# Rotating the expert loop of a MoE kernel by half a block, with indices found three blocks ahead

## The chip, the core and the metric

The kernel runs on one core of a Trainium2 chip (trn2). The metric is the device time of one execution in microseconds (us), taken as the median of three runs. One further execution was recorded by the hardware profiler; all rows below are from that one.

The engines are named as in the profile: PE (TensorE: matmuls; PEld is its weight load), DVE (VectorE), ACT (ScalarE), POOL (GpSimd) and SP (SyncE, which here only issues transfers). Each engine runs its own program, and the programs meet only at semaphores.

## What is computed

One layer of an encoder over 1024 frames of width 1024: a mixer of four head groups, a cross-attention to a memory, and a mixture of experts. Only the last part is touched:

```python
def moe_ffn(h, router_w, router_bias, wg, wu, wd, sg, su, sd):
    ...
    # 1024 frames x TOP_K = 6 experts each, sorted by expert,
    # each expert's list padded to whole blocks of EXPERT_BLOCK = 128 rows
    def expert_block(args):
        rows, g, e = args
        xb = x_pad[rows]                                  # gather 128 frames
        hb = jax.nn.silu(xb @ wg[e]) * (xb @ wu[e])       # 1024 -> 256, gate and up
        return (hb @ wd[e]) * g[:, None]                  # 256 -> 1024, times the gate
    yb = lax.map(expert_block, (...))
    routed = jnp.zeros((t + 1, d), h.dtype).at[buf_tok].add(yb.reshape(npad, d))[:t]
```

There are 64 experts. With this input the lists make 74 blocks of 128 rows, so 37 turns of two blocks.

## The kernel before

Ahead of the expert loop lie the attention layers, the router and the shared expert; behind it the result `acc` is read back and normalised.

The expert loop runs on five engines at once, each with its own loop over `turns`, two blocks per turn (`b` = 0 and 1, here called slots; block number g = 2i + b). Every buffer exists twice, one per slot. What each engine does for block g, in its order:

- **SP** (lines 609 to 626) reloads the slot's weights for block g + 2: gate and up (1 MB each) when all four parts of `gu_split` are done, then the down matrix (1 MB) when `y_full` says that block g's output is complete. If the next block has the same expert, nothing is loaded.
- **ACT** (1449 to 1459) rounds the gate and up weights of block g + 1 (four casts to `gu_hi`), applies Silu to block g, copies the transposed rows of block g + 1 (`copy_rows`), and copies block g's output from PSUM to `y_exp`.
- **DVE** (1877 to 1897) copies block g's indices and gates to `idx_now` and `gate_now`, makes the one-hot matrix that finds the frames of a later block (`one_hot`), makes three of the four rests `gu_lo` of the next weights (`split_weights`), multiplies Silu(gate) by up and the gate (line 1888), copies the transposed product (line 1892), makes the rests of the next rows (`split_rows`), reads out the frames that PE found (`frames`), and makes the fourth rest.
- **PE** (1140 to 1167) runs the 24 gate and up matmuls (each product is done in three parts: hi*hi, hi*lo, lo*hi), finds frames of a later block by eight small matmuls, transposes the rows of block g + 1, transposes the product of block g, and runs the down matmuls of block g.
- **POOL** (749 to 761) gathers the rows of block g + 2 from `h_table`, and adds block g's output to `acc` by an indirect transfer that accumulates (called the scatter below). Only one scatter may be in flight, since two blocks can hold the same frame.

Since `idx_now[:, b]` is what the scatter reads, DVE may overwrite it only when the scatter of block g - 2, which used the same slot, has landed:

```python
dve.wait_ge(idx_ready, 2 * i + b + 1)
dve.wait_ge(scattered, 32 * i + 16 * b + 16)
nc.vector.tensor_copy(idx_now[:, b:b + 1], idx_new[:, b:b + 1])
```

Everything that DVE does for the block stands behind this wait. On PE the transposes of the product (`h_ready`) and the down matmuls (`ht_copied`) follow in the same block as the gate and up matmuls that they need.

Of the kernel before, what the change touches and what calls it, by code (L numbers as in the profile page):

```python
# [13 lines left out]
BF16 = mybir.dt.bfloat16  # L14
I32 = mybir.dt.int32
# [4 lines left out]
P = 128  # L20
S = 1024
# [95 lines left out]
def build(nc, ins, out, h_res, h_table, acc):  # L117
# [45 lines left out]
    with ExitStack() as ctx:  # L163
# [229 lines left out]
        moe_setup, moe_step = sem("moe_setup"), sem("moe_step")  # L393
        pool_pace, sp_pace, out_scale = sem("pool_pace"), sem("sp_pace"), sem("out_scale")
# [29 lines left out]
        iota_s = sb("iota_s", [P, P])  # L424
# [19 lines left out]
        d8 = sb("d8", [P, NT])  # L444
        blk_base = sb("blk_base", [P, 2])
        idx_new = sb("idx_new", [P, 2], I32)
        gate_new = sb("gate_new", [P, 2])
        idx_now = sb("idx_now", [P, 2], I32)
        gate_now = sb("gate_now", [P, 2])
        idx_tmp = sb("idx_tmp", [P, 2, 2])  # L450
# [25 lines left out]
        MAX_TURNS = (MAX_BLOCKS + 1) // 2  # L476

# [9 lines left out]
        def _(sp):  # L487
# [104 lines left out]
            def load_expert(e, slot):  # L592
                for n in range(2):
                    sp.dma_start(gu_w[slot][:, n, :], exp_gu[n][bass.ds(e, 1)].rearrange("o p f -> p (o f)")
                                 ).then_inc(gu_loaded[slot][n], 16)
# [6 lines left out]
            for b in range(2):  # L602
                e = sp.value_load(table[0:1, STREAM1 * b:STREAM1 * b + 1], min_val=0, max_val=N_EXP - 1)
                load_expert(e, b)
                if b == 0:
                    sp.wait_ge(idx_ready, 2)
                load_expert_down(e, b)
            turns = sp.value_load(table[0:1, TURNS:TURNS + 1], min_val=1, max_val=MAX_TURNS)
            with sp.Fori(0, turns) as i:
                for b in range(2):  # L610
                    e = sp.value_load(table[0:1, bass.ds(i + 1 + STREAM1 * b, 1)], min_val=0, max_val=N_EXP - 1)
                    fresh = sp.value_load(table[0:1, bass.ds(i + FRESH + STREAM1 * b, 1)], min_val=0, max_val=1)

                    sp.wait_ge(gu_split, 2 * GU_PARTS * i + GU_PARTS * (b + 1))
                    sp.sem_inc(sp_pace, 1)
                    with sp.If(fresh == 1):
                        load_expert(e, b)
                    with sp.If(fresh == 0):
                        sp.sem_inc(gu_loaded[b][0], 16)
                        sp.sem_inc(gu_loaded[b][1], 16)  # L620
                    sp.wait_ge(y_full, 2 * i + b + 1)
                    sp.sem_inc(sp_pace, 1)
                    with sp.If(fresh == 1):
                        load_expert_down(e, b)
                    with sp.If(fresh == 0):
                        sp.sem_inc(wd_loaded[b], 16)
            for b in range(2):
                for n in range(2):
                    sp.wait_ge(gu_loaded[b][n], 16 * turns + 16)
                sp.wait_ge(wd_loaded[b], 16 * turns + 16)  # L630

            load_gb("ln3_g", "ln3_b")
            sp.wait_ge(scattered, 32 * turns + 32)
            sp.wait_ge(gu_split, 2 * GU_PARTS * turns + GU_PARTS)
# [9 lines left out]
        def _(pool):  # L644
# [68 lines left out]
            nc.gpsimd.iota(iota_s[:, :], [[1, P]], base=0, channel_multiplier=0,  # L713
                           allow_small_or_imprecise_dtypes=True).then_inc(consts_ready, 1)
            for n, (base, mult) in enumerate(((0, 1), (-S, -1), (S, 1))):
                nc.gpsimd.iota(pcol[:, n:n + 1], [[0, 1]], base=base, channel_multiplier=mult,
                               allow_small_or_imprecise_dtypes=True).then_inc(consts_ready, 1)
            for b in range(2):

                nc.gpsimd.iota(slot_cols[:, b, :, 0], [[P, NT]], base=0, channel_multiplier=0,  # L720
# [3 lines left out]
                nc.gpsimd.memset(slot_cols[:, b, :, 2], 1.0).then_inc(consts_ready, 1)  # L724
# [14 lines left out]
            def gather(slot, wait):  # L739
                pool.indirect_dma_start(xg_rows[:, slot, :], None, h_table[:, :],  # L740
                                        bass.IndirectOffsetOnAxis(ap=idx_new[:, slot:slot + 1], axis=0)
                                        ).then_inc(gathered[slot], 16)

            for j in range(2):
                pool.wait_ge(idx_ready, j + 1)
                gather(j, None)
            pool.wait_ge(acc_stored, 16 * NT)
            turns = pool.value_load(table[0:1, TURNS:TURNS + 1], min_val=1, max_val=MAX_TURNS)
            with pool.Fori(0, turns) as i:
                for b in range(2):  # L750
                    pool.wait_ge(idx_ready, 2 * i + b + 3)
                    pool.sem_inc(pool_pace, 1)
                    pool.wait_ge(xt_full, 4 * i + 2 * b + 2)
                    pool.sem_inc(pool_pace, 1)
                    gather(b, None)
                    pool.wait_ge(scattered, 32 * i + 16 * b + 32)
                    pool.sem_inc(pool_pace, 1)
                    pool.wait_ge(y_ready, 2 * i + b + 2)
                    pool.sem_inc(pool_pace, 1)
# [1179 lines left out]
```

## Time and profile before

| | |
|---|---|
| median of 3 runs | 2259.77 us (2256.28 to 2267.57) |
| the profiled execution | 2267.69 us, of which the span from first to last instruction is 2265.9 us |
| first to last scatter issued (74 scatters, 73 intervals) | from 1253.27 to 2206.00 us of the span: 952.73 us, 13.05 us per block |
| busy over the whole span | PE 87%, DVE 54%, ACT 35%, POOL 17% |
| share of the 16 DMA engines between first and last scatter | 0.88, moving 286 GB/s |

Shares over the whole span mix stages with different limits. The change touches only the expert loop and a few instructions ahead of it, so the loop is read by itself: its length is the sum of the intervals from scatter to scatter, and the question at each is what ended last before the scatter could be issued. In the profile "us to landing" of a transfer counts from the start of its issue.

### The profile page before, as it was taken

The page shows a single profiled execution, that of the slowest core. Times are in us where ns is not written, and L with a number is a line of the kernel's source. Part 1 is how long each engine was busy: PE and PEld are TensorE (multiplying, and loading weights), DVE is VectorE, ACT ScalarE, POOL GpSimd, SP SyncE. Part 2 cuts the span into 40 slices and gives each one's busy share as a digit, 9 for nine tenths or more (in the row PEclk, how much of TensorE's full clock was granted, in tenths as well). Part 3 has the DMA queues.
Part 4 walks back from the last instruction along what each step waited for, and adds up shares of the span by engine and source line. Part 5 has one row for each costly group of instructions (what it writes and reads, how often), then busy time and mean ns, then how long its engine had stood idle before and what let it go on. Part 6 is the DMA issues. An engine that isn't in the chain of part 4 may idle for free.

```text
span 2265.9 us, 25974 instructions
## 1 busy us (share of the span) xinstructions
PE 1981.9 (87%) x8152; PEld 1270.0 (56%) x8153; DVE 1225.6 (54%) x2424; ACT 802.0 (35%) x1301; POOL 377.9 (17%) x253
## 2 busy tenths in 40 slices
PE   6999999979989999989897888898888889888980
PEld 3465565644644588657543555565555656555650
DVE  5866334252532421142256766776666767676766
ACT  3114323242431021350211445454444445444542
POOL 7200001000003300000150212121212122212223
PEclk9999999989999999999998989999989989899995
DMA  5210010000240040210116899899989898988864
GB/s 197 65 37 19 4 34 1 1 1 1 94 149 38 37 135 33 98 74 1 65 65 254 302 299 313 282 295 315 311 244 311 280 312 274 295 278 248 290 191 166
DMA packets 100731, 363.01 MB, mean 160 GB/s; under 512 B 13645, under 2 KB 43457, under 8 KB 75713
## 3 DMA queue, kind: packets, MB, share of 16 engines
q1 hardware_dynamic: 77632, 278.33, 33.0%
q0 software_dynamic: 21888, 79.70, 14.8%
q10 hardware_dynamic: 1152, 4.19, 0.5%
q8 instruction: 37, 0.61, 0.1%
q14 instruction: 22, 0.17, 0.0%
HBM read 301.38 MB, written 60.82 MB: 160 GB/s over the span
## 4 chain that ended last, share of the span: by engine, by line
PE 56%; DMA 19%; DVE 12%; ACT 5%; issue 5%; DVEq 1%; SPq 1%; POOLq 0%; POOL 0%; ACTq 0%
DMA acc<-arena,idx_now 17%; PE psum L809 13%; PE psum L1164 8%; PE psum L963 5%; DVE gu_lo L1860 5%; PE psum L1010 4%; PE psum L865 4%; PE psum L838 3%; PE psum L897 3%; PE psum L1061 3%; PE psum L999 3%; PE psum L782 2%; PE psum L1147 2%; ACT arena L1459 1%; PE psum L1040 1%
## 5 line engine op out<-in xcount | busy, mean ns | idle before, releaser
L1860 DVE TENSOR_TENSOR gu_lo<-gu_w,gu_hi 128x1024 fp32r<-128x1024 f32 x300 | 353.4, 1219 | 30.4 <-ACT gu_hi L1440 29.8
L1164 PE MATMUL psum<-arena 128*128 128x512 f32 x592 | 321.4, 693 | 38.2 <-DVE arena L1892 38.2
L1440 ACT CAST gu_hi<-gu_w 128x1024 fp32r<-128x1024 f32 x300 | 293.1, 1050 | 42.2 <-DVE arena L1755 32.8
L809 PE MATMUL psum<-arena 128*128 128x512 f32 (+1 forms) x640 | 284.9, 606 | 10.2 <-issue 3.2
L1147 PE MATMUL psum<-gu_hi,xgT_hi 128*128 128x512 f32 x592 | 261.8, 442 | 4.6 <-DVE xgT_lo L1850 4.6
L1147 PE MATMUL psum<-gu_hi,xgT_lo 128*128 128x512 f32 x592 | 232.1, 392 | 0.0
L1147 PE MATMUL psum<-gu_lo,xgT_hi 128*128 128x512 f32 x592 | 231.8, 392 | 0.0
L1164 PEld LDWEIGHTS psum<-arena 128*128 128x128 f32 x592 | 123.9, 220 | 189.8 <-issue 135.4
L1459 ACT COPY arena<-psum 128x1024 f32<-128x1024 f32 x74 | 75.1, 1015 | 406.1 <-PE psum L1164 386.1
L809 PEld LDWEIGHTS psum<-arena 128*128 128x128 f32 (+1 forms) x640 | 121.2, 191 | 165.9 <-issue 160.5
L1540 DVE TENSOR_REDUCE negm<-psum 128x1 f32<-128x256 f32 (+7 forms) x128 | 84.1, 672 | 188.2 <-PE psum L869 188.0
L740 POOL DMA_INDIRECT arena<-h_table,idx_new x76 | 79.4, 1045 | 566.8 <-DVE idx_new L1843 557.8
L760 POOL DMA_INDIRECT acc<-arena,idx_now x74 | 120.5, 1629 | 223.6 <-ACT arena L1459 132.7
L1147 PEld LDWEIGHTS psum<-gu_hi,xgT_hi 128*128 128x128 f32 x592 | 112.1, 189 | 44.3 <-issue 19.1
L865 PE MATMUL psum<-arena 128*128 128x512 f32 (+3 forms) x352 | 130.3, 484 | 6.6 <-ACT arena L1259 2.8
L782 PE MATMUL psum<-ident,arena 128*128 128x128 f32 (+1 forms) x629 | 104.3, 293 | 35.7 <-DMA arena<-in_conv_w 11.3
L1147 PEld LDWEIGHTS psum<-gu_lo,xgT_hi 128*128 128x128 f32 x592 | 112.0, 189 | 38.7 <-issue 17.5
L685 POOL TENSOR_TENSOR arena<-arena,gb 128x1024 f32<-128x1024 f32 x24 | 57.4, 2392 | 438.1 <-PE psum L782 335.7
L1147 PEld LDWEIGHTS psum<-gu_hi,xgT_lo 128*128 128x128 f32 x592 | 111.7, 189 | 24.3
L1259 ACT ACTIVATE arena<-psum,negm 128x256 f32<-128x256 f32 (+7 forms) x128 | 84.8, 664 | 102.4 <-DVE negm L1540 99.0
L897 PE MATMUL psum<-arena 128*64 128x128 f32 x696 | 98.6, 284 | 22.7 <-ACT arena L1278 21.5
L963 PE MATMUL psum<-arena 128*128 128x512 f32 x256 | 111.9, 599 | 5.0 <-ACT arena L1313 5.0
(263 smaller groups left out, 2805.8 us busy)
## 6 DMA issues: line engine op xcount, KB each, us to landing
gu_w<-in_exp_wg SPq DMA_DIRECT2D x65, 1024.0 KB, 7.2
gu_w<-in_exp_wu SPq DMA_DIRECT2D x65, 1024.0 KB, 10.7
arena<-in_exp_wd SPq DMA_DIRECT2D x65, 1024.0 KB, 5.9
h_res<-arena SPq DMA_DIRECT2D x16, 512.0 KB, 2.6
arena<-h_res SPq DMA_DIRECT2D x16, 512.0 KB, 7.4
arena<-in_xkv SPq DMA_DIRECT2D x8, 1024.0 KB, 7.6
arena<-in_w_in SPq DMA_DIRECT2D x12, 512.0 KB, 6.1
arena<-in_x SPq DMA_DIRECT2D x8, 512.0 KB, 6.0
```

Of the source, the lines that this page charges most:

```text
L760: pool.indirect_dma_start(acc[:, :], bass.IndirectOffsetOnAxis(ap=idx_now[:, b:b + 1], axis=0), y_exp[:, b, :], None, compute_op=ALU.add). ...
L782: mm = nc.tensor.transpose(dst, src, ident[0:src.shape[0], 0:src.shape[0]])
L809: mm = nc.tensor.matmul(dst[0:m, HALF * half:HALF * half + HALF], w[:, k, c0:c0 + m], hT[:, k, HALF * half:HALF * half + HALF], start=(k = ...
L865: nc.tensor.matmul(dst[:, c:c + w], q[:, P * tile:P * tile + P], k[:, P * keys[0] + c:P * keys[0] + c + w], start=True, stop=c + w < n)
L897: mm = nc.tensor.matmul(dst, VAL[kind][:, kt, vc:vc + 64], probsT[:, s % 2, j, :], start=(j == 0), stop=(j == len(keys) - 1))
L963: mm = nc.tensor.matmul(wide[tile % 2][:, HALF * c:HALF * c + HALF], src[:, k, P * tile:P * tile + P], big_w[:, k, HALF * c:HALF * c + HAL ...
L1010: mm = nc.tensor.matmul(wide[(IT_XQ + n) % 2][:, HALF * half:HALF * half + HALF], w[:, slot, k, c0:c0 + P], h[:, k, HALF * half:HALF * hal ...
L1147: mm = nc.tensor.matmul(wide[0][:, HALF * b:HALF * b + HALF].rearrange("p (n f) -> p n f", n=2), x[:, b, k, :], w[b].rearrange("p n (k f) ...
L1164: mm = nc.tensor.matmul(wide[1][:, HALF * c:HALF * c + HALF], hT_exp[:, b, k, :], wd_w[b][:, k, HALF * c:HALF * c + HALF], start=(k == 0), ...
L1440: nc.scalar.copy(gu_hi[b][:, q // 2, U * (q % 2):U * (q % 2) + U], gu_w[b][:, q // 2, U * (q % 2):U * (q % 2) + U]).then_inc(gu_rounded, 1)
L1459: nc.scalar.copy(y_exp[:, b, :], wide[1]).then_inc(y_ready, 1)
L1860: nc.vector.tensor_tensor(gu_lo[b][:, q // 2, cols_q], gu_w[b][:, q // 2, cols_q], gu_hi[b][:, q // 2, cols_q].bitcast(F32), ALU.subtract) ...
```

## The change

The loop of every engine now begins and ends half a block later in the work: the stages of two neighbouring blocks are interleaved. `turns` becomes `last_turn` (one less), and the first and last pieces stand outside the loop.

- PE: gate and up of block g + 1 come ahead of the down matmuls of block g. The order is gate/up(g + 1), rows of g + 2, frames, down(g), transposes of the product of g + 1.
- DVE no longer waits for a scatter and keeps no `idx_now` and `gate_now`. Index and gate of each block stay in a table `frame` (two columns per block), found three blocks ahead. One reduction gives both (before: four instructions); for that PE adds a ninth small matmul with `pad_row`. All four weight rests are made in one piece.
- ACT copies the transposed product (`hidden_copied`), which DVE did before; it stands behind the output copy of the block before.
- POOL gathers three blocks ahead. Both the gather and the scatter now take their index from a small integer tile that POOL itself makes by a copy out of `frame` (`idx_in`, `idx_out`), and wait for that copy (`idx_moved`).
- SP reloads gate and up separately, each when its half of the split is done, and reloads the down matrix of block g behind the gate and up of a later block.

```diff
 # SP
-                    sp.wait_ge(gu_split, 2 * GU_PARTS * i + GU_PARTS * (b + 1))
+                for n in range(2):
+                    sp.wait_ge(gu_split, 2 * GU_PARTS * i + GU_PARTS * b + GU_PARTS // 2 * (n + 1))
...
+                reload_gate_up(0, i + 1)
+                reload_down(0, i)
+                reload_gate_up(1, i + 1)
+                reload_down(1, i)
 # POOL
+            def gather_rows(b, at, moved):
+                nc.gpsimd.tensor_copy(idx_in[:, b:b + 1], frame[:, b, at]).then_inc(idx_moved, 1)
+                pool.wait_ge(idx_moved, moved)
...
+            def scatter_rows(b, i, moved):
+                pool.wait_ge(scattered, 32 * i + 16 * b + 32)
+                pool.sem_inc(pool_pace, 1)
+                nc.gpsimd.tensor_copy(idx_out[:, :], frame[:, b, bass.ds(2 * i, 1)]).then_inc(idx_moved, 1)
+                pool.wait_ge(idx_moved, moved)
+                pool.sem_inc(pool_pace, 1)
+                pool.wait_ge(y_ready, 2 * i + b + 2)
...
+                gather_ahead(1, i, 4 * i + 5)
+                scatter_rows(0, i, 4 * i + 6)
 # PE
+                nc.tensor.matmul(sbank[:, 8 * b:8 * b + 6], pad_row[:, :], first_col[:, :],
+                                 start=False, stop=True).then_inc(idx_full, 1)
...
+            with pe.Fori(0, last_turn) as i:
+                gate_up(1, i)
+                next_rows(1, i)
+                down(0, i)
+                hidden_transposed(1, i)
+                gate_up(0, i + 1)
+                next_rows(0, i + 1)
+                down(1, i)
+                hidden_transposed(0, i + 1)
 # ACT
+                next_weights(1, i)
+                activated(1, i)
+                next_rows(1, i)
+                output_rows(0, i)
+                hidden_copied(1, i)
 # DVE
-                    dve.wait_ge(idx_ready, 2 * i + b + 1)
-                    dve.wait_ge(scattered, 32 * i + 16 * b + 16)
-                    nc.vector.tensor_copy(idx_now[:, b:b + 1], idx_new[:, b:b + 1])
-                    step(nc.vector.tensor_copy(gate_now[:, b:b + 1], gate_new[:, b:b + 1]), i)
...
-                    nc.vector.tensor_copy(hT_exp[:, b], obank[:, 256 * b:256 * b + 256]
-                                          .rearrange("p (k r) -> p k r", k=2)).then_inc(ht_copied, 1)
...
+            def block_work(b, i, count):
...
+                one_hot(1 - b, e, count)
+                split_weights(1 - b, 2 * GU_PARTS * i + GU_PARTS * (b + 1), range(GU_PARTS))
+                hidden_rows(b, i)
+                split_rows(1 - b, 4 * i + 2 * b + 2)
+                dve.wait_ge(idx_full, 2 * i + b + 4)
+                frames(1 - b, bass.ds(2 * i + 2 * b + 2, 2))
```

On PE, in the second half of the loop before, behind the gate and up matmuls (line 1147) and the frames of a later block: the rows of the next block (line 1130) are followed by the product's transposes (1156), the down matmuls (1164), and then the next block's gate and up.

```order
L1130 MATMUL psum<-ident,arena 128x128 [waits xt_copied]
L1130 MATMUL psum<-ident,arena 128x128 x3
L1154 REGISTER_ALU
L1156 MATMUL psum<-ident,arena 128x128 [waits h_ready]
L1156 MATMUL psum<-ident,arena 128x128
L1164 MATMUL psum<-arena 128x512 [waits y_ready,wd_loaded0,ht_copied]
L1164 MATMUL psum<-arena 128x512 x3
```

The same place on PE after the change: rows (line 1174), frames (1161 and the added 1163), the down matmuls of the block before (1209), then the product's transposes (1198).

```order
L1174 MATMUL psum<-ident,arena 128x128 [waits xt_copied]
L1174 MATMUL psum<-ident,arena 128x128 x3
L1157 ISA
L1159 REGISTER_ALU [waits onehot_ready]
L1161 MATMUL psum<-slot_cols,arena 128x6 [waits idx_ready]
L1161 MATMUL psum<-slot_cols,arena 128x6 x7
L1163 MATMUL psum<-first_col,pad_row 128x6
L1209 MATMUL psum<-arena 128x512 [waits y_ready,wd_loaded1,ht_copied]
L1209 MATMUL psum<-arena 128x512 x3
L1196 REGISTER_ALU
L1198 MATMUL psum<-ident,arena 128x128 [waits h_ready]
L1198 MATMUL psum<-ident,arena 128x128
```

So the down matmuls have moved from behind the product's transposes to ahead of them, and are those of another block. On DVE, the start of a block's work before the change, with the wait for the scatter in its second row:

```order
L1880 REGISTER_ALU [waits idx_ready]
L1881 COPY idx_now<-idx_new 128x1 [waits scattered]
L1882 COPY gate_now<-gate_new 128x1
L1822 REGISTER_ALU
L1883 ISA [waits moe_step]
L1883 TENSOR_LOAD arena
L1883 ISA x2
L1826 ISA [waits idx_full]
L1826 TENSOR_SCALAR d<-arena,blk_base 128x8
```

and the same place after it:

```order
L1983 TENSOR_LOAD arena
L1983 ISA x2
L1984 ISA
L1929 ISA [waits idx_full]
L1929 TENSOR_SCALAR slot_cols<-arena,blk_base 128x8
L1921 REGISTER_ALU
L1931 ISA [waits moe_step]
L1931 COPY slot_cols<-arena 128x8x3
```

The two copies and the wait for `scattered` have gone. On POOL, one gather and one scatter before the change (`acc<-arena` is the scatter):

```order
L753 ISA [waits idx_ready]
L740 DMA arena<-h_table,idx_new 128x1024 [waits xt_full]
L756 ISA
L758 REGISTER_ALU [waits scattered]
L760 DMA acc<-arena,idx_now 1152x1024 [waits y_ready]
```

and one scatter and the gather behind it after the change:

```order
L788 ISA [waits scattered]
L788 COPY idx_out<-arena 128x1
L791 REGISTER_ALU [waits idx_moved]
L793 DMA acc<-arena,idx_out 1152x1024 [waits y_ready]
L778 ISA
L780 ISA [waits idx_ready]
L761 ISA [waits xt_full]
L761 COPY idx_in<-arena 128x1
```

The wait for the scatter before now has a copy and a wait for that copy between itself and the next scatter.

## Rows read from the trace of the kernel before

**Rows 1.** Busy time by stretch: us, busy per engine, PE clock, DMA share, GB/s.
```profile
core 0: us, PE busy (x) PEld busy (x) DVE busy (x) ACT busy (x) POOL busy (x), PEclk, DMA share, GB/s
1253.27:1401.52 148.25, 130.94 (x556) 86.47 (x555) 98.50 (x195) 70.01 (x90) 28.91 (x23) 0.91 0.94 314
1369.00:1382.00 13.00, 10.17 (x48) 7.12 (x47) 8.07 (x14) 6.36 (x8) 2.62 (x2) 0.90 1.02 349
1253.27:2206.00 952.73, 839.01 (x3642) 560.38 (x3640) 660.58 (x1309) 458.15 (x585) 195.38 (x146) 0.94 0.88 286
```

**Rows 2.** Chain that ended last, two blocks: start us, us, what.
```profile
1701.01 11.72 DMA acc<-arena,idx_now
1712.75 0.07 DVE idx_now L1881
...
1715.88 3.49 DVE gu_lo L1860 x3
...
1719.82 0.52 PE psum L1156 x2
...
1720.84 5.32 PE psum L1164 x8
...
1726.26 1.03 ACT arena L1459
```

**Rows 3.** Timeline of POOL, same stretch: start us, us, instruction, idle before.
```profile
1701.01 1.58 POOL L760 DMA_INDIRECT acc<-arena,idx_now  x1 [3.39 <-ACT arena L1459]
1709.13 1.04 POOL L740 DMA_INDIRECT arena<-h_table,idx_new  x1 [6.54 <-DVE idx_new L1843]
1713.62 1.58 POOL L760 DMA_INDIRECT acc<-arena,idx_now  x1 [3.45 <-DMA acc<-arena,idx_now]
...
1728.10 1.58 POOL L760 DMA_INDIRECT acc<-arena,idx_now  x1 [3.60 <-ACT arena L1459]
```

**Rows 4.** The scatter's line L760 by itself, all 74.
```profile
DMA to landing us min/median/max: 6.3/11.0/12.2
```

**Rows 5.** Chain that ended last, the last two blocks (no weights loaded).
```profile
2189.20 3.70 PE psum L1164 x8
2192.90 5.45 PE psum L1147 x24
...
2198.55 1.00 PE psum L1130 x8
2200.37 3.71 PE psum L1164 x8
```

**Rows 6.** Waits from 1300 to 2150 us: total us, times, longest.
```profile
DVE idx_now L1881 <- DMA acc<-arena,idx_now: 108.0, 57, 3.9
```

**Rows 7.** Groups of instructions: busy us, mean ns, idle before and its releaser.
```profile
L716 POOL IOTA pcol<- 128x1 f32 x3 | 0.3, 127 | 0.0
L710 POOL MEMSET tri_b<- 128x128 bf16 x1 | 0.2, 209 | 0.2 <-POOL arena L707 0.2
L1860 DVE TENSOR_TENSOR gu_lo<-gu_w,gu_hi 128x1024 fp32r<-128x1024 f32 x260 | 306.3, 1219 | 29.6 <-ACT gu_hi L1440 29.4
L1832 DVE TENSOR_TENSOR arena<-iota_s,d 128x1024 bf16<-128x1024 f32 x65 | 79.6, 1225 | 2.4
```

**Rows 8.** Timeline of POOL and DVE side by side, two places outside the loop.
```profile
780.86 2.68 POOL L686 TENSOR_TENSOR arena<-arena,gb 128x1024 f32<-128x1024 f32 x1
781.25 2.57 DVE L1664 CAST h_hi<-h_raw 128x512 fp32r<-128x512 f32 x1
...
2222.36 0.16 DVE L1916 SCALAR_TENSOR_TENSOR xneg<-mv,rstd 128x1 f32<-128x1 f32 x1
...
2248.58 2.34 POOL L771 TENSOR_TENSOR arena<-arena,gb 128x1024 f32<-128x1024 f32 x1 [2.63 <-DVE arena L1911]
2248.60 2.33 DVE L1916 SCALAR_TENSOR_TENSOR xneg<-mv,rstd 128x1 f32<-128x1 f32 x1
```

**Rows 9.** DMA issues: times, KB each, median us to landing.
```profile
gu_w<-in_exp_wg SPq DMA_DIRECT2D x65, 1024.0 KB, 7.2
```

More of the change, by code:

```diff
@@ L607, in _ @@
                 load_expert_down(e, b)
[L608 to L612, printed above, removed]
-                    sp.wait_ge(gu_split, 2 * GU_PARTS * i + GU_PARTS * (b + 1))
+            last_turn = sp.value_load(table[0:1, TURNS:TURNS + 1], min_val=MIN_TURNS - 1, max_val=MAX_TURNS - 1)
@@ L618, in _ @@
                     with sp.If(fresh == 0):
[L619 to L630, printed above, removed]
+                        sp.sem_inc(gu_loaded[b][n], 16)
@@ L737, in _ @@
             pool.wait_ge(h_stored, 16 * NT)
[L739 to L744, printed above, removed]
+            def gather_rows(b, at, moved):
+                nc.gpsimd.tensor_copy(idx_in[:, b:b + 1], frame[:, b, at]).then_inc(idx_moved, 1)
+                pool.wait_ge(idx_moved, moved)
+                pool.sem_inc(pool_pace, 1)
+                pool.indirect_dma_start(xg_rows[:, b, :], None, h_table[:, :],
+                                        bass.IndirectOffsetOnAxis(ap=idx_in[:, b:b + 1], axis=0)
+                                        ).then_inc(gathered[b], 16)
@@ new lines, in gate_up @@
+            def gate_up(b, i):
+                pe.wait_ge(xt_copied, 4 * i + 2 * b + 2)
+                pe.wait_ge(gu_split, 2 * GU_PARTS * i + GU_PARTS * b + GU_PARTS)
+                for k in range(KD):
+                    for n, (x, w) in enumerate(((xgT_hi, gu_hi), (xgT_hi, gu_lo), (xgT_lo, gu_hi))):
+                        mm = nc.tensor.matmul(wide[0][:, HALF * b:HALF * b + HALF].rearrange("p (n f) -> p n f", n=2),
+                                              x[:, b, k, :], w[b].rearrange("p n (k f) -> p k n f", k=KD)[:, k],
+                                              start=(k == 0 and n == 0), stop=(k == KD - 1 and n == 2))
+                mm.then_inc(gu_full, 1)
@@ new lines, in hidden_transposed, with down @@
+            def hidden_transposed(b, i):
+                pe.wait_ge(h_ready, 2 * i + b + 1)
+                for k in range(2):
+                    mm = nc.tensor.transpose(obank[:, 256 * b + P * k:256 * b + P * k + P],
+                                             h_exp[:, b, k, :], ident[:, :])
+                mm.then_inc(ht_full, 1)
+            def down(b, i):
+                pe.wait_ge(ht_copied, 2 * i + b + 1)
+                pe.wait_ge(wd_loaded[b], 16 * i + 16)
+                pe.wait_ge(y_ready, 2 * i + b + 1)
+                for c in range(2):
+                    for k in range(2):
+                        mm = nc.tensor.matmul(wide[1][:, HALF * c:HALF * c + HALF], hT_exp[:, b, k, :],
+                                              wd_w[b][:, k, HALF * c:HALF * c + HALF],
+                                              start=(k == 0), stop=(k == 1))
+                mm.then_inc(y_full, 1)
@@ L1170, in _ @@
+            gate_up(1, last_turn)
+            down(0, last_turn)
+            hidden_transposed(1, last_turn)
+            down(1, last_turn)
         @block.scalar
@@ L1447, in _ @@
             act.wait_ge(table_ready, 1)
[L1448 to L1459 removed]
+            last_turn = act.value_load(table[0:1, TURNS:TURNS + 1], min_val=MIN_TURNS - 1, max_val=MAX_TURNS - 1)
@@ new lines, in activated, with next_rows, hidden_copied @@
+            def activated(b, i):
+                act.wait_ge(gu_full, 2 * i + b + 1)
+                nc.scalar.activation(h_flat[:, b, :], wide[0][:, HALF * b:HALF * b + D_EXP],
+                                     ACT.Silu).then_inc(silu_done, 1)
+            def next_rows(b, i):
+                for n in range(2):
+                    copy_rows(1 - b, n, 4 * i + 2 * b + n + 3)
+            def hidden_copied(b, i):
+                act.wait_ge(ht_full, 2 * i + b + 1)
+                nc.scalar.copy(hT_exp[:, b], obank[:, 256 * b:256 * b + 256]
+                               .rearrange("p (k r) -> p k r", k=2)).then_inc(ht_copied, 1)
```

261 lines of the change are left out of this document (136 added, 125 removed).

## The prediction

> **What bounds the kernel now.** I read the loop from scatter to scatter, since each block ends in one: 73 intervals in 952.73 us, 13.05 us each [rows 1]. First I read the stretches for a full engine. PE is at a granted clock of 0.94 and has holes; the DMA engines are at 0.88 over the loop and at 0.94 where every block loads weights [rows 1]. Neither is full, so something waits. The chain of waits names it: a scatter (11.72 us), then DVE's copy of the index, which waited for it, then DVE's rests, the product's transposes on PE, the down matmuls, the output copy on ACT, and the next scatter of the same slot at 1728.10 [rows 2, 3]. This ring is 27.09 us long and serves two blocks, as the two slots share the engines: 13.55 us per block. The wait of DVE that closes it cost 108.0 us of DVE's time in 65 blocks [rows 6].
>
> The other scatter of the pair fits inside: it is issued at 1713.62, 0.89 us after the first has landed [rows 2, 3], and POOL says that it waited for that landing and for nothing else. So one scatter of two is held by the scatter before it (interval 12.61 us), the other by the ring through DVE (14.48 us) [rows 3].
>
> **What the change removes.** DVE's wait for the scatter and both copies go, so the ring opens: DVE can make one-hot, rests and product as soon as weights and PSUM are there. On PE the down matmuls of the block before now cover the way Silu, product, transposes, copy, which PE waited out in line 1156 before. DVE gives one copy of the product to ACT and needs one reduction for four small instructions; neither engine ends the interval (DVE is busy 661, ACT 458 of 952.73 us [rows 1]), so I price these at nothing. On ACT the product's copy stands behind the output copy of the block before; PE has its own down matmuls and a whole gate/up (5.45 us [rows 5]) ahead of needing it. The ninth small matmul is covered by PE's holes. SP's split reload frees each half of a buffer some 2.4 us earlier (two rests of 1.219 us [rows 7]) and puts the down matrix behind it, which has nearly two blocks until its use: nothing, unless the DMA engines are full (below).
>
> **What is late next.** Three things are left, and the largest sets the interval.
>
> PE. The last two blocks load nothing, and PE still waits a little for the product there: from down to down 11.17 us. Its pieces are 5.45 + 1.00 + 3.70 us [rows 5] and 0.52 us for the product's transposes [rows 2], 10.67 us. A light interval is between these: 11.0 us.
>
> The scatters, one after another. This ring stays, and the change lengthens it. It is landing, plus POOL's way from landing to the next issue, 0.89 us, plus what stands newly in between: the copy of the index and the wait for it. Landing: 11.0 us median of all 74, 11.72 us in the chain [rows 2, 4]; I take 11.2 us for blocks that load weights, as that median holds some light blocks. The copy's own time: the nearest row is a POOL instruction on 128x1, 0.127 us; the wait of POOL for its own result, 0.2 us [rows 7]. No row shows a small POOL copy beside DVE in this loop. But POOL and DVE do hold each other up: a DVE instruction of 0.16 us took 2.33 us while a POOL instruction of 2.34 us ran, and POOL's 2.34 us became 2.68 beside a DVE cast [rows 8]. In the loop the DVE instructions on two SBUF tiles are four rests and a one-hot per block, 4 x 1.219 + 1.225 = 6.1 us [rows 7] of some 12.7, so the copy meets one with a chance of 0.48 and then waits half of it, 0.61 us: 0.29 us on average. So the copy costs 0.127 + 0.2 + 0.29 = 0.62 us. Its bounds are 0.33 us (never meets one) and 0.33 + 1.22 = 1.55 us (always waits out a whole one). A gain is excluded: it is an added instruction between a wait and the issue that the wait holds. I take 0.62, as the meeting has no reason to be in step. The sum is 11.2 + 0.89 + 0.62 = 12.7 us.
>
> The Trainium skill, page "GPSIMD Engine Reference", section "1. Specifications", says the same of the cause: GpSimd's SBUF interface is shared with VectorE, with contention from VectorE instructions that have two SBUF inputs. By it every rest and one-hot can hold the copy; the rows agree for the instructions that they show.
>
> The DMA engines. From 1253.27 to 1401.52 lie 11 intervals of 13.48 us at a share of 0.94, which is 12.67 us of DMA time per block that loads weights. The highest share that a stretch shows is 1.02, at 349 GB/s [rows 1]. At that rate the same packets need 12.67 / 1.02 = 12.4 us. So this limit lies 0.3 us below the scatters'.
>
> **The sum.** 65 blocks load weights [rows 9], two of them ahead of the loop, so I count 63 heavy intervals and 10 light ones: 63 x 12.7 + 10 x 11.0 = 910 us, against 952.73: 42.7 us less. Something is given back once, when the pipeline fills: the first scatter now comes behind gate/up and rows of a second block, 5.45 + 1.00 = 6.5 us later [rows 5]; it pays at the start of a chain of scatters, so nothing returns it. Ahead of the loop DVE waits for one more index, but has shorter work for each: nothing. Net 36 us. The profiled execution of 2267.69 us becomes 2232; it lies 7.9 us above the median of the runs, and from the median of 2259.77 I get **2224 us**.
>
> **Rivals.**
>
> The copy is cheap and the DMA engines are the bound. Copy 0.33 and landing 11.0 give 12.2 us, below the DMA limit of 12.4: 63 x 12.4 + 110 = 891, 61.5 less, minus 6.5: **2205 us**. For it: the limits are only 0.3 us apart. Against: a share of 1.02 has to be held without a break, which no stretch longer than a block shows.
>
> The scatter takes longer and eats the gain. In the chain's pair the 11.72 us scatter had a gather issued during its flight (1709.13 [rows 3]); after the change the gather is released by the rows of the next block, half a block behind each scatter, so every scatter has one. Then 11.72 + 0.89 + 0.62 = 13.23 us, 63 x 13.23 + 110 = 943, 9 less, minus 6.5: **2257 us**, no change. For it: fuller DMA engines also make each transfer slower. Against: the other scatters already fly among 3 MB of weights.
>
> Slower: POOL's copy waits out a whole DVE instruction each time. DVE now makes four rests back to back, and runs free of the scatter, so the moment of landing can lock to that run. Then 11.2 + 0.89 + 1.55 = 13.64 us, 63 x 13.64 + 110 = 969, 17 more, plus 6.5: **2283 us**. It decides from a copy cost of 1.18 us on, where 63 intervals of 13.27 us plus 110 use up the 952.73 less 6.5. Against it: in rows 8 POOL lost 0.33 us, not the length of a run. The rule of the Trainium skill above ("GPSIMD Engine Reference", "1. Specifications"), taken to its end, is this rival.
>
> The change doesn't do what it says: ACT still carries a ring. Its output copy waits for the scatter two blocks back, and now the product's copy and the next casts stand behind that. If that wait were reached each time, the old 26 to 27 us per pair would stay: **2258 us** and the fill. Against: that scatter has nearly a whole interval to land before the copy is due.
>
> **Chances.** Forecast 0.42; DMA engines 0.20; longer scatter 0.17; slower by the copy 0.14; ring through ACT 0.07. About 0.5% (11 us) is what a measurement of this kernel can tell from no change. Faster by more: the first two and a little of the third, 0.64. Slower by more: 0.14 and a rest, 0.15. Within: 0.21. The range reaches from a little below the DMA case, 2198, to past the no-change cases, 2268, and leaves out the slower rival and a small tail below, 2 in 10.
>
> **What would show it.** DVE's wait for the scatter and PE's wait in line 1156's place are gone (if PE still waits for the product, the rotation fails). Nearly all scatters wait for the landing of the one before, at even intervals of 12.4 to 13.0 us, no longer 12.6 and 14.5 in turn. The gap from landing to issue is 1.5 us; 1.2 speaks for the DMA rival with a share near 1.0, 2.1 or more for the slower one. A median landing of 11.7 us and more is the third case. The wait of ACT's output copy for a scatter should be rare. The forecast is wrong if the scatters' ring is not what POOL waits for.

## The result and the profile after

| | before | after |
|---|---|---|
| median (lowest to highest) | 2260.02 us (2256.28 to 2267.57) | 2109.58 us (2103.99 to 2112.27) |
| ratio to before, 95% interval | 1 | 0.9331 (0.9306 to 0.9357) |
| the profiled execution, its span | 2267.69, 2265.9 us | 2111.14, 2109.4 us |
| first to last scatter, per block | 952.73, 13.05 us | 786.70, 10.78 us |
| first scatter issued at | 1253.27 us | 1266.36 us |

The kernel became 6.7% faster: 150 us where 36 were forecast, and 88 us below the low end of the range. The direction was right; the size was not. The loop became 166.0 us shorter. The first scatter comes 13.1 us later, and what follows the last scatter is 3.6 us shorter. (The forecast started from the median of the first three runs, 2259.77 us.)

Busy time by stretch of the kernel after, with the columns of [rows 1]: the whole loop, and 600 us inside it.

```profile
1266.36:2053.06 786.70, 776.09 (x3724) 557.98 (x3722) 555.17 (x814) 462.26 (x643) 269.01 (x288) 1.00 0.98 342
1300.00:1900.00 600.00, 597.06 (x2887) 430.62 (x2886) 434.42 (x637) 357.61 (x500) 205.55 (x220) 1.00 1.01 355
```

Against [rows 1], PE has hardly a hole left (776 of 786.70 us busy; before 839 of 952.73), its granted clock is 1.00 in place of 0.94, and the DMA engines are at 0.98 and 342 GB/s in place of 0.88 and 286. Of the 166 us, 103 are holes of PE that went, and 63 are busy time of PE, which became less at the higher clock although the ninth small matmul was added. Two resources stand near their end at once. What one block looks like on PE, from the timeline of PE (start us, us, line, form, count):

```profile
1506.39 1.06 PE L1174 MATMUL psum<-ident,arena 128*128 128x128 f32 x8
1507.29 0.34 PE L1161 MATMUL psum<-slot_cols,arena 128*128 128x6 bf16 x8
1507.56 0.38 PE L1163 MATMUL psum<-first_col,pad_row 1*128 1x6 f32 x2
1507.87 3.70 PE L1209 MATMUL psum<-arena 128*128 128x512 f32 x8
1511.41 0.39 PE L1198 MATMUL psum<-ident,arena 128*128 128x128 f32 x2
1511.56 0.49 PE L1189 MATMUL psum<-gu_hi,xgT_hi 128*128 128x512 f32 x1
...
1517.15 1.06 PE L1174 MATMUL psum<-ident,arena 128*128 128x128 f32 x8
...
1518.63 1.13 PE L1209 MATMUL psum<-arena 128*128 128x512 f32 x2
```

(The last row is cut off by the end of the stretch shown.) From down to down it is 10.76 us, with one group of matmuls running into the next. That figure stands over most of the loop: of the 73 steps from down to down, 59 are 10.75 us within 0.05, the last two are short, and twelve are 10.8 to 11.5 us. Over the whole loop PE waited once, 1.2 us, for ACT's copy of the product, and otherwise only for the gathered rows of a later block (total us, times, longest):

```profile
PE psum L1174 <- DMA arena<-h_table,idx_in: 2.9, 9, 0.5
```

POOL in the same stretch (start us, us, instruction, idle before it and what ended that):

```profile
1500.23 0.18 POOL L788 CAST idx_out<-arena 128x1 int32 x1 [7.47 <-DMA acc<-arena,idx_out]
1501.38 1.59 POOL L793 DMA_INDIRECT acc<-arena,idx_out  x1 [0.97 <-POOL idx_out L788]
...
1511.65 0.63 POOL L788 CAST idx_out<-arena 128x1 int32 x1 [6.36 <-DMA acc<-arena,idx_out]
1513.27 1.59 POOL L793 DMA_INDIRECT acc<-arena,idx_out  x1 [0.98 <-ACT arena L1538]
```

The scatter by itself (who waited for it, us and times; then its landings), to be read against [rows 4]:

```profile
  POOL idx_out L788: 370.7, 72
  ACT arena L1538: 128.6, 29
...
DMA to landing us min/median/max: 6.0/9.9/11.4
```

72 of 74 scatters wait for the landing of the one before, as forecast. The landings are shorter: 9.14 us on average (10.43 before), and 18 of 74 take 10.2 us or more (62 before). The chain of waits, with these landings in it, looks like a loop that the scatters bound. The rows of PE look like a loop that PE bounds. Only runs can tell these apart.

### The profile page after: what moved, and what is told of

Its sections match the earlier page's. It is cut to its first block, busy times and chain, and to the rows that moved or that the text cites. A ratio compares the mean times of both kernels' runs of the same rounds, so it can differ in the third digit from the quotient of the medians.

```text
span 2109.4 us, 27594 instructions
## 1 busy us (share of the span) xinstructions
PE 1928.7 (91%) x8296; PEld 1275.7 (60%) x8297; DVE 1125.6 (53%) x1925; ACT 811.5 (38%) x1369; POOL 457.9 (22%) x402
## 4 chain that ended last, share of the span: by engine, by line
PE 60%; DMA 23%; DVE 5%; ACT 4%; issue 4%; POOL 1%; SPq 1%; POOLq 1%; DVEq 0%; ACTq 0%
DMA acc<-arena,idx_out 21%; PE psum L852 13%; PE psum L1189 7%; PE psum L1006 5%; PE psum L1209 4%; PE psum L1053 4%; PE psum L908 4%; PE psum L881 3%; PE psum L1104 3%; PE psum L940 3%; PE psum L1042 3%; PE psum L825 3%; PE psum L1083 2%; PE psum L1097 1%; PE psum L1065 1%
## 5 line engine op out<-in xcount | busy, mean ns | idle before, releaser
L1956 DVE TENSOR_TENSOR gu_lo<-gu_w,gu_hi 128x1024 fp32r<-128x1024 f32 x296 | 342.7, 1220 | 166.2 <-ACT gu_hi L1508 166.2
L1209 PE MATMUL psum<-arena 128*128 128x512 f32 x592 | 273.7, 605 | 1.2 <-ACT arena L1531 1.2
L1189 PE MATMUL psum<-gu_hi,xgT_hi 128*128 128x512 f32 x592 | 239.4, 404 | 2.1 <-DVE xgT_lo L1946 2.1
L1209 PEld LDWEIGHTS psum<-arena 128*128 128x128 f32 x592 | 106.4, 189 | 109.1 <-issue 106.2
L793 POOL DMA_INDIRECT acc<-arena,idx_out x74 | 124.7, 1685 | 75.8 <-ACT arena L1538 34.4
L825 PE MATMUL psum<-ident,arena 128*128 128x128 f32 (+1 forms) x629 | 103.8, 293 | 35.6 <-DMA arena<-in_conv_w 11.2
L1006 PE MATMUL psum<-arena 128*128 128x512 f32 x256 | 113.2, 605 | 5.8 <-ACT arena L1381 5.8
L825 PEld LDWEIGHTS psum<-ident,arena 128*128 128x128 f32 (+1 forms) x629 | 71.3, 146 | 68.7 <-issue 16.1
```

The source lines that it names most:

```text
L793: pool.indirect_dma_start(acc[:, :], bass.IndirectOffsetOnAxis(ap=idx_out[:, :], axis=0), y_exp[:, b, :], None, compute_op=ALU.add).then_i ...
L825: mm = nc.tensor.transpose(dst, src, ident[0:src.shape[0], 0:src.shape[0]])
L1006: mm = nc.tensor.matmul(wide[tile % 2][:, HALF * c:HALF * c + HALF], src[:, k, P * tile:P * tile + P], big_w[:, k, HALF * c:HALF * c + HAL ...
L1189: mm = nc.tensor.matmul(wide[0][:, HALF * b:HALF * b + HALF].rearrange("p (n f) -> p n f", n=2), x[:, b, k, :], w[b].rearrange("p n (k f) ...
L1209: mm = nc.tensor.matmul(wide[1][:, HALF * c:HALF * c + HALF], hT_exp[:, b, k, :], wd_w[b][:, k, HALF * c:HALF * c + HALF], start=(k == 0), ...
L1956: nc.vector.tensor_tensor(gu_lo[b][:, q // 2, cols_q], gu_w[b][:, q // 2, cols_q], gu_hi[b][:, q // 2, cols_q].bitcast(F32), ALU.subtract) ...
```

## The experiments

Each is one edit of the kernel after, unless it says otherwise. Lines behind a view are from 1300 to 1900 us and have the columns of [rows 1], so that they stand against 597.06 us of PE, 1.01 and 355 GB/s above.

**No weights loaded in the loop.** This leaves out that part of the input; only the semaphores are counted on.

```diff
-                    with sp.If(fresh == 1):
-                        load_expert_half(e, b, n)
-                    with sp.If(fresh == 0):
-                        sp.sem_inc(gu_loaded[b][n], 16)
+                    sp.sem_inc(gu_loaded[b][n], 16)
...
-                with sp.If(fresh == 1):
-                    load_expert_down(e, b)
-                with sp.If(fresh == 0):
-                    sp.sem_inc(wd_loaded[b], 16)
+                sp.sem_inc(wd_loaded[b], 16)
```

> The changed kernel without any reload of expert weights inside the loop (SyncE only counts up the semaphores; the first two experts' weights serve all blocks). It gives the interval that is left when neither weight traffic nor a slow scatter can hold a block. If PE is what sets the changed kernel's interval of 10.78 us, the interval stays within 0.2 us of it (10.6 to 10.8, execution 2095 to 2112 us) with landings of 6 to 7 us. If the scatters behind full DMA engines set it, the interval falls to PE's own 10.5 us or less (loop under 767 us, execution under 2092 us).

Measured: 2104.97 us in one run. Busy time by stretch:

```profile
1300.00:1900.00 600.00, 600.00 (x2904) 434.85 (x2904) 436.05 (x643) 364.07 (x502) 228.50 (x224) 1.00 0.48 98
```

Taking away nearly three quarters of the traffic (355 to 98 GB/s) changes the time by 5 us, and 2104.97 us lies within the runs of the kernel after (2103.99 to 2112.27). Landings fall to 6.67 us on average, 2 scatters in place of 72 wait for the one before, and PE goes on at 10.75 us in every block but the last two. So POOL's waits for the scatters, 371 us of them, cost the kernel after at most these 5 us.

**PE's order put back alone.**

```diff
             with pe.Fori(0, last_turn) as i:
                 gate_up(1, i)
                 next_rows(1, i)
-                down(0, i)
                 hidden_transposed(1, i)
+                down(1, i)
                 gate_up(0, i + 1)
                 next_rows(0, i + 1)
-                down(1, i)
                 hidden_transposed(0, i + 1)
+                down(0, i + 1)
```

> The changed kernel with PE's order put back alone: gate/up, rows, frames, product's transposes and down of the same block; all other engines as changed. If the rotation on PE carries the gain, PE again waits about 1.3 us per block for the product (and loses clock behind it), 12.0 us per block or more, execution 2200 us or more. If the gain is the removal of DVE's wait for the scatter, the scatters' ring (11.4 us with weights) hides most of that wait: 2115 to 2150 us.

Measured: 2200.13 us, ratio 0.9714 (0.9668 to 0.9759); the loop is 877.2 us, 12.02 per block. Waits from 1300 to 1900 us (total us, times, longest):

```profile
PE psum L1209 <- ACT arena L1531: 52.9, 49, 1.2
```

PE waits 1.1 us before each down, for the copy of the transposed product; from down to down it is 11.9 and 12.2 us in turn. With all else as changed, PE's order is worth 90 of the 150 us.

**DVE's wait for the scatter put back alone**, at the head of a block's work.

```diff
             def block_work(b, i, count):
+                dve.wait_ge(scattered, 32 * i + 16 * b + 16)
```

> The changed kernel with DVE's wait for the scatter two blocks back put back at the start of each block's work, all else as changed. If that ring was what held the kernel before, it now holds this one, and longer, since gate/up of the next block lies in it: landing 10 to 11, DVE's one-hot and rests 7.3, gate/up and rows 6.8, down 3.7, output copy and issue 1.9 us, 30 us for two blocks, 15 us per block, execution 2400 us or more. If the wait is mostly over when it is reached, 2110 to 2150 us.

Measured: 2750.34 us, ratio 1.2142 (1.2086 to 1.2199); 19.55 us per block. Waits from 1300 to 1900 us:

```profile
DVE slot_cols L1929 <- DMA acc<-arena,idx_out: 358.8, 30, 13.0
...
PE psum L1161 <- DVE arena L1933: 198.0, 30, 8.1
```

In the rotated order PE needs DVE's one-hot (line 1933) ahead of the down matmuls of the block before, so this wait holds the very output for which the next scatter waits: from a landing to the next issue it is 12.5 us by the median, against 1.40 in the kernel after. It is worse than before the change, and worse than I had set down: the rotation is only worth having together with the wait's removal.

**Gate and up reloaded together**, when all four rests are done.

```diff
-                for n in range(2):
-                    sp.wait_ge(gu_split, 2 * GU_PARTS * i + GU_PARTS * b + GU_PARTS // 2 * (n + 1))
-                    sp.sem_inc(sp_pace, 1)
+                sp.wait_ge(gu_split, 2 * GU_PARTS * i + GU_PARTS * b + GU_PARTS)
+                sp.sem_inc(sp_pace, 1)
```

> The changed kernel with gate and up reloaded together again, when all four rests are done, as before; all else as changed. If spreading the loads is what shortened the landing of a scatter from 11.0 to 10.0 us, landings with weights go back to 11 us, intervals to 12.4 us, execution 2160 us or more. If not, the landing stays at 10 us and the execution within 10 us of 2110 us.

Measured: 2116.82 us, ratio 0.9352 (0.9309 to 0.9395), whose interval overlaps that of the kernel after; 10.86 us per block, mean landing 9.31 us. The half a buffer that comes free earlier is not what shortened the landings.

**The index converted ahead of the wait for the scatter**, with two index columns.

```diff
-                pool.wait_ge(scattered, 32 * i + 16 * b + 32)
-                pool.sem_inc(pool_pace, 1)
-                nc.gpsimd.tensor_copy(idx_out[:, :], frame[:, b, bass.ds(2 * i, 1)]).then_inc(idx_moved, 1)
+                nc.gpsimd.tensor_copy(idx_out[:, b:b + 1], frame[:, b, bass.ds(2 * i, 1)]).then_inc(idx_moved, 1)
                 pool.wait_ge(idx_moved, moved)
                 pool.sem_inc(pool_pace, 1)
+                pool.wait_ge(scattered, 32 * i + 16 * b + 32)
+                pool.sem_inc(pool_pace, 1)
```

> The changed kernel with one edit: GpSimd converts a block's output indices before it waits for the scatter of the block before (two index columns in place of one), so the conversion and its hand-over leave the way from one landing to the next issue. That way is 1.40 us in the changed kernel and should come down to about 0.9 us. If TensorE sets the interval of 10.78 us (it is busy for 597.06 of the 600 us from 1300 to 1900 us), the time stays within 0.3% of 2110 us. If the ring of the scatters sets it (each of 72 scatters waits for the landing before it), 0.5 us of 73 blocks go, 36 us: 2074 us. If the DMA engines set it (share 1.01), the time stays and the landing grows by the 0.5 us.

Measured: 2107.33 us, ratio 0.9323 (0.9299 to 0.9347): no change. The median way from landing to issue fell from 1.40 to 0.96 us, and the mean landing grew from 9.14 to 9.60. Every step from down to down is now 10.75 us but the last two. This is what the forecast with PE as the bound asks for, with the scatters a little behind it.

**Less work for PE.** The product lo * hi is left out of gate and up, so part of the computation is missing: 16 in place of 24 matmuls.

```diff
-                    for n, (x, w) in enumerate(((xgT_hi, gu_hi), (xgT_hi, gu_lo), (xgT_lo, gu_hi))):
+                    for n, (x, w) in enumerate(((xgT_hi, gu_hi), (xgT_hi, gu_lo))):
```

> The changed kernel without the third of the three products that make up gate and up (the low part of the rows times the rounded weights): 16 in place of 24 matmuls a block, so part of the computation is left out, 1.8 us of TensorE a block. The traffic is the same. If TensorE alone sets the interval, it falls to 8.9 us and the time by 73 x 1.8 = 131 us, to 1979 us. If the ring of the scatters is the next limit, it falls to 9.14 + 1.40 = 10.54 us or so: 2092 us. If the DMA engines already set it, nothing changes: 2105 to 2115 us with a share of 1.00 or more, and TensorE idle for 1.8 us a block.

Measured: 2106.84 us, ratio 0.9323 (0.9291 to 0.9355). Busy time by stretch:

```profile
1300.00:1900.00 600.00, 539.48 (x2407) 360.49 (x2408) 429.38 (x633) 347.15 (x495) 199.53 (x220) 0.93 1.00 354
```

PE now has holes and a lower granted clock, and the time is the same. From down to down it is 8.9 us in some blocks and up to 13 in others. The step is 1.9 us longer than the 8.92 us that this work takes of PE alone (measured below, with both gone); PE idles for 1.1 of them (1.8 were expected), and 0.8 are longer busy time at the lower clock. Nearly all of the idle time, 60.5 us from 1300 to 1900 us, is one wait:

```profile
PE psum L1174 <- DMA arena<-h_table,idx_in: 58.0, 33, 3.1
```

So PE feels the traffic through the gather. POOL issues the gather right behind a scatter (2.95 us by the median), hence behind POOL's wait for the scatter before, and the 71 gathers that were issued while a scatter was in flight all landed after that scatter, by 3.75 us in the median. So the traffic alone also holds the loop at 10.8 us per block. The two limits lie on top of each other.

**Both gone**: that product and the loads of weights left out.

> The changed kernel without the third product of gate and up and without any load of weights in the loop (both parts of the computation are left out). Each alone left the time at 2105 to 2107 us. If TensorE and the traffic are two limits that happen to stand at the same 10.7 us a block, both gone lets the interval fall to 8.9 us of TensorE or to the ring of 6.67 + 1.40 = 8.1 us, whichever is longer: 2110 - 73 x 1.85 = 1975 us. If a third thing that neither touches sets it (GpSimd, VectorE or ScalarE in turn), the time stays at 2100 us or so.

Measured: 1970.74 us, ratio 0.8713 (0.8685 to 0.8741). Busy time by stretch:

```profile
1300.00:1900.00 600.00, 600.00 (x2937) 421.52 (x2937) 517.89 (x766) 420.00 (x600) 250.96 (x269) 1.00 0.57 118
```

8.92 us per block, and PE never idle. Each edit alone gave 3 to 5 us, both together 139. This is the signature of two limits of one size, and it excludes a third at that place that neither edit touches.

**That product left out, and the index converted early.**

> The changed kernel without the third product of gate and up (part of the computation is left out, 1.8 us of TensorE a block) and with the index conversion ahead of the wait for the scatter. Without that product alone the kernel stayed at 2107 us with TensorE idle for a tenth of the loop, so something else stands at 10.7 us. If that is the ring of the scatters (9.28 + 1.40 us), 0.5 us of 73 blocks go: 2070 us. If it is the DMA engines (share 1.00, 354 GB/s), the landing grows by 0.5 us and the time stays at 2100 to 2110 us.

Measured: 2093.32 us, ratio 0.9244 (0.9213 to 0.9275). The step is 10.53 us per block against 10.81. The way from landing to issue is 0.49 us shorter on average; 0.28 of that come back as time, and 0.21 went into the landing, whose mean grew from 9.28 to 9.49. That lies between the two cases: the ring of scatters (with the gathers behind it) holds the loop, as shortening it pays, but its landing gives part of the gain back, at a share of 1.02 and 362 GB/s.

**PE's order put back, and that product left out.**

> The changed kernel with TensorE's five parts in the order of the kernel before, and without the third product of gate and up (part of the computation is left out). With the order put back alone it took 2200 us, 12.02 us a block, with landings of 10.0 us and 332 GB/s for each unit of DMA share, against 352 in the changed kernel. If the lower rate comes from the order, which starts the loads and the scatter together, the ring stays at 10.0 + 1.40 = 11.4 us or more: 2155 us or above. If TensorE's way of 12.0 us was the limit there and the rate only followed, taking 1.8 us away lets the interval fall to the 10.7 us of the traffic: 2105 to 2115 us.

Measured: 2111.44 us, ratio 0.9329 (0.9294 to 0.9363). Busy time by stretch, with the kernel that had only PE's order put back first, then this one:

```profile
1300.00:1900.00 600.00, 547.10 (x2573) 391.35 (x2572) 395.49 (x568) 316.69 (x444) 173.93 (x198) 0.99 0.96 319
```

```profile
1300.00:1900.00 600.00, 524.96 (x2449) 359.71 (x2448) 441.94 (x635) 356.70 (x498) 197.96 (x220) 0.97 1.01 355
```

With PE's order as before, but PE short enough, the traffic is back at 355 GB/s and 10.77 us per block. So the order of PE is not what made the engines move bytes faster.

**The kernel before, no weights loaded in its loop** (that part of the input is left out).

> The kernel before with the weights of the experts of its first two blocks kept for the whole loop, so no weights are loaded in the loop and that part of the input is left out. If the landing of the scatter under the weight traffic set its 13.05 us a block, the landing falls from 10.43 on average to some 6.7 us and the interval to TensorE's way of 11.0 us of [rows 5]: 2263 - 73 x 2 = 2113 us or so. If the order of the work alone held the kernel before at 13 us, it stays above 2230 us.

Measured: 2133.77 us in one run; from down to down 11.20 us in every block, mean landing 6.27 us. So weight traffic cost the kernel before 13.05 - 11.20 = 1.85 us per block, some 130 us in all, and costs the kernel after 5 us at most. The change made the loop nearly deaf to its own loads: with them it is worth 150 us, without them 29 (2133.77 to 2104.97, one run each).

**The last index matmul in bf16**, two rows (0 to 127, and 1024) in place of one row of f32.

```diff
-        pad_row, first_col = sb("pad_row", [1, P]), sb("first_col", [1, 6])
+        pad_row, first_col = sb("pad_row", [2, P], BF16), sb("first_col", [2, 6], BF16)
...
-            nc.gpsimd.iota(pad_row[:, :], [[1, P]], base=S, channel_multiplier=0,
+            link(nc.gpsimd.memset(pad_row[:, :], float(S)))
+            nc.gpsimd.iota(pad_row[0:1, :], [[1, P]], base=0, channel_multiplier=0,
```

> The changed kernel with one edit: the last small matmul of the index search, which adds the addresses of empty slots, has bf16 operands of two rows in place of f32 operands of one. It takes 0.38 us of TensorE a block now, and some 0.1 us then by the eight bf16 matmuls in front of it, which take 0.34 us together. If TensorE sets the interval, 0.28 us of 73 blocks go, 20 us: 2090 us. If the ring of the scatters or the DMA engines set it: within 0.3% of 2110 us.

Measured: 2101.51 us, ratio 0.9300 (0.9273 to 0.9326). Most steps of PE are 10.50 us now, 0.25 less, but more of them are longer (up to 11.6 us), since PE waits for gathered rows (8.0 us in 13 waits from 1300 to 1900 us, against 2.9 in 9), and these come behind the scatters. So it lies between its two cases.

**Both small edits**, the bf16 operands and the early conversion: the fastest kernel that leaves nothing out.

> Both edits on the changed kernel: the index conversion ahead of the wait for the scatter and the bf16 operands of the last index matmul. If TensorE sets the interval and the ring stands 0.2 us behind it, each edit makes room for the other: 10.78 - 0.28 = 10.5 us, 2090 us, and a little below what the bf16 edit gives alone if the ring took over there. If the ring alone sets it, 2074 us, as with the early conversion alone. If the DMA engines set it, 2105 to 2115 us.

Measured: 2091.13 us, ratio 0.9260 (0.9235 to 0.9285), which lies wholly below that of the kernel after. Each limit is moved a little, so both together pay 18 us where the edits alone gave 2 and 8. This is the first case, and the forecast of 2090 us holds.

## Why the prediction was wrong

**The wait on DVE and its ring.** Right. The wait is gone, and the two intervals in turn (12.6 and 14.5 us) with it. PE no longer waits for the product before its transposes.

**PE.** The light interval of 11.0 us, between 10.67 and 11.17, measured 10.75. It was put down as the limit of ten light blocks; it became that of the whole loop. So the ninth small matmul, priced at nothing because PE's holes cover it, is not free: the run with bf16 operands took 0.25 us off most steps.

**From landing to issue.** Right in sum, but partly by luck: 0.89 + 0.62 = 1.51 us forecast, 1.40 measured (median). The copy is 0.183 us by the median (0.127 forecast), at most 1.239 us, and 0.33 on average, so contention adds 0.14 us and not 0.29. Without contention the copy and the wait for it add 0.50 us (1.40 against 0.90 before) and not 0.33. The two misses nearly cancel. POOL's row at 1511.65 above shows a long one, 0.63 us, beside a one-hot on DVE:

```profile
1511.03 1.22 DVE L1933 TENSOR_TENSOR arena<-minus_slot,slot_cols 128x1024 bf16<-128x1024 bf16 x1
```

The one-hot ends at 1512.25, the copy at 1512.28. The mechanism of the slower rival is real (all 16 copies of 0.30 us or more end 0.04 us after a rest or a one-hot), but it strikes 16 of 74 times, and PE hides it. The Trainium skill (page "GPSIMD Engine Reference", section "1. Specifications") has GpSimd contend with VectorE instructions of two SBUF inputs on a shared interface; this row agrees.

**The step that failed** is the size of the two traffic terms in "63 x 12.7 + 10 x 11.0": a landing of 11.2 us for every block that loads weights, and a DMA limit of 12.4 us "at that rate the same packets need". Measured, the landing is 9.1 us on average (10.0 by the median from 1300 to 1900 us), and where PE does not bound it, the traffic of the changed kernel takes 10.8 us per block in place of 12.4 to 12.7. So PE's 10.75 us, and not the scatters' 12.7, set the heavy blocks too. That the two now stand at the same place is not something the forecast saw. Two things were wrong in it.

First, I added heavy and light blocks, each by its own limit. But the weights have two buffers and the outputs two, so a load need not end in its own block, and a scatter may lag and catch up: intervals between scatters go from 7.58 to 13.01 us in the kernel after, while PE keeps its 10.75. The traffic had to be priced over the loop. From [rows 1], 0.88 x 952.73 = 838 us of DMA time, over 1.02, is 822 us, 11.26 per block in place of the forecast's 12.47. That alone is 88 us of the missed 123, if the buffers can hold so much lag. They held some: in the first 11 intervals every block loads weights, the scatters come 11.56 us apart, and PE has no hole:

```profile
1266.36:1393.57 127.21, 127.21 (x618) 92.10 (x617) 93.66 (x138) 76.41 (x106) 43.55 (x44) 1.00 1.01 361
```

At 12.4 us apart the lag would have grown about twice as fast, and no run shows that the buffers hold that; so the 88 us are the most that this point can claim.

Second, packet time was held to be fixed. The whole loop before used 838 us of DMA time for 272 MB (286 GB/s); after, 0.98 x 786.70 = 771 us for 269 MB. That is 7% less per byte; in the first 11 intervals, too, the 12.67 us of DMA time per block became 11.7 (1.01 x 127.21 / 11). By that ratio 11.26 us become 10.5, just under PE's 10.75, which then set the 786.7 us. Reading the step from a share of 0.94 to 1.02 as all the room there is was therefore wrong. The Trainium skill warns of this reading: the page "Perfetto Trace Analysis", section "Identifying the Most-Contended Engine", would have DMA judged by its throughput against a core's HBM peak and not by occupancy. The Trainium skill's figure, on the same page under "Engine Utilization", is 358 GB/s per core on trn2; as an estimate from it, the 272 MB would have needed 761 us or 10.4 us per block. Under "Roofline" the Trainium skill's page calls this the share of a core when both cores of a pair are active, and puts a single core's practical ceiling at about 120% of it; as an estimate from that, 634 us or 8.7 us per block. The runs agree that the share misleads, but 358 GB/s is no limit in them: 342 GB/s over the loop, 361 in its first 11 intervals, and 362 from 1300 to 1900 us with less PE and the early conversion, at 10.53 us per block. The higher figure no run came near.

The fill went the other way: 6.5 us forecast, 13.1 measured, of which some is spread between executions (the first scatter came at 1257.6 us with gate and up reloaded together and at 1268.9 us with the early conversion, and both kernels start alike). Why the rest of it is longer than gate/up and rows is not shown. The rival "DMA engines are the bound" was nearest, but used the same fixed 12.4 for its 2205 us. The "longer scatter" fell altogether: 71 of 74 scatters now have a gather issued during their flight, and they land sooner. Its premise was not new either, as 63 of 74 had one before. The ring through ACT exists (its output copy met a scatter in flight 29 times, 128.6 us, where I had called that rare), but PE did not wait for it.

**Still open:** why the same bytes cost less DMA time and why a scatter under load lands in 10.0 us where it took 11.0 (medians from 1300 to 1900 us). The spread of gate and up (2117 us together) and PE's order (355 GB/s with either) are excluded as causes. How the gather and the earlier down loads bear on it wasn't tried. The gather is issued 8.9 us behind a scatter before, 5.9 with PE's order put back, and 3.0 in the kernel after (medians), in the order in which the GB/s for each unit of share rise (below); that one causes the other is not shown.

## What to carry to other kernels

A transfer that must be early enough is no longer priced block by block once it is buffered across blocks: take DMA time over the whole loop, and let heavy blocks borrow from light ones, as far as the buffers hold the lag of a run of heavy ones. A DMA share measured under a loop that waits is no reserve that can be extrapolated; a run without the loads shows in one number what they cost. Where removing either of two loads changes nothing, remove both before calling either free.

## What the runs showed of the hardware

The DMA share is not a measure of rate. For this mix of weight loads, gathers and scatters, GB/s for each unit of share from 1300 to 1900 us was 325 before (296 / 0.91), 330 with DVE's wait put back (198 / 0.60), 332 with PE's order put back (319 / 0.96), and 351 after (355 / 1.01). So a byte took less of the engines' time in the full loop, but not in step with the rate alone: 198 and 296 GB/s stand at nearly the same figure. Without weight loads, which is another mix, it was 204 (98 / 0.48).

A scatter's landing is not fixed: in the kernel after, with PE as the bound, the early conversion made its way to issue 0.44 us shorter by the median, and its landing then took 0.46 us longer on average. A gather that was issued while a scatter was in flight never landed before it: 0 of 63 before and 0 of 71 after, with its landing 3.3 and 3.8 us behind the scatter's by the median.

PE's granted clock is 1.00 from 1300 to 1900 us in the kernel after, so all of that stretch is at the upper of its two levels, 2.4 GHz. With the third product left out, PE busy for 539 of 600 us, the mean is 0.93; the loop was no longer for it, since the traffic set its pace there.
